# The down projection of a streaming encoder step with the tokens as the stationary operand: hi and lo parts for 128 tokens, f32 in four column groups for the last 32, and the final norm along the free axis

## The chip, the cores and the metric

The kernel runs on one Trainium2 chip, on 8 cores that share nothing while they run. Seven cores take 147 tokens each of a prompt of 1024 tokens, the eighth takes the 64 tokens of a sample with its caches. All run the same program on different data. The metric is the device time in microseconds (us) of the slowest core for one execution. TensorE is the matmul engine, VectorE (DVE), ScalarE (ACT) and GpSimd (POOL) do elementwise work, SyncE (SP) issues the DMA transfers.

## The reference

One layer: a modulated RMSNorm, three head groups in parallel (latent attention, retention, stick-breaking attention), an output projection, and then the channel sub-layer, which the change is about, and the final norm:

```python
x = x + g1 * mix
h = rmsnorm(x, p["g_norm2"][l]) * (1.0 + sc2) + sh2
up = h @ p["w_up"][l]                      # 1024 -> 2 x 2816
a, b = up[..., :D_FF], up[..., D_FF:]
a_ext = jnp.concatenate([prev, a], axis=1)
conv = p["conv_b"][l] + w[0] * a_ext[:, 0:L]
for j in range(1, CONV_W):                 # CONV_W = 3
    conv = conv + w[j] * a_ext[:, j:j + L]
y = (jax.nn.silu(conv) * b) @ p["w_down"][l]   # 2816 -> 1024
x = x + g2 * y                             # g2 comes from c: silu(c) @ w_ada + b_ada
y = rmsnorm(x, p["g_final"])
```

Everything is float32. The outputs are y and the new caches.

## The kernel before

Each engine's program is written out by hand. Two lists set the order: `USES` is TensorE's order of PSUM banks (name, bank, who reads it), `STAGES` the order of steps that ACT, DVE and POOL walk through; each takes from a step what is its own. Engines meet through counting semaphores, and an engine runs its instructions strictly in its list's order. Names of the table are `D` = 1024, `P` = 128, `KT` = 8, `FF` = 2816, `NF` = 22, `OWN` = 147 tokens of a core, `HALO` = 2, `Q` = 149.

Data is feature-major: features on the partitions, tokens along the free axis. A weight tile of 128x128 is the stationary operand, 147 or 149 tokens stream past it. The weights come in chunks of 128 x 1024 words (512 KB) through a ring of 19 slots (`raw_slots`); SP loads chunk i as soon as the chunk 19 places before it has been used. Two kinds of matmul occur. A plain f32 matmul leaves two MATMUL records in the trace. In the first stages (`project`, `three`) the operands are cut into a rounded part `hi` (ACT, a copy to float32r) and the rest `lo` (DVE, a subtraction); three float32r matmuls of one record each (hi hi, hi lo, lo hi) stand for one f32 matmul.

The stretches that matter here:

- `ada_rows` (L1623, early): per call 8 f32 matmuls of 128x32 stationary and 256 moving columns, which write to partitions 0, 32, 64 and 96 of one bank in turn, so that they lie in four column groups of the array. They stand between full-array float32r matmuls (L1646, L1650).
- `T1`/`T2` (L1719, `three`): the tokens are the stationary operand there, and float32r weights of 288 or 512 columns move.
- Output projection `wo`, residual `res`, norm sums `N2` (L1949), `h2` (ACT and DVE), then the up projection: `ua{f}`, `ub{f}` for f = 0..21 (L1961), 8 f32 matmuls each. Groups of three f share a bank. Per group ACT copies `ua` (`conv`), POOL sums the convolution, ACT takes Silu, and DVE multiplies with `ub` (`u`).
- `MC5` (L1699): 16 records that turn the sums of the gate g2 into a column of `mod`.
- Down projection `dn{d}.{p}` (L1580, in `plain`): for each of 8 blocks d of 128 output features, 22 f32 matmuls over `u`, in chunks of 8, 8 and 6; the first three blocks take their last chunk late, so that the last groups of `u` are ready.
- After each block: DVE adds gate times sum to `res` (L1558), ACT squares it (L1221) and scales it by `g_final` (L1222), POOL adds the squares up. At the end `FS` (L1947, L1949: ones times the squares) gives the sum over features, ACT makes its rstd (L1015, L1017), DVE and POOL multiply (L1564, L990), and SP stores y in three parts (L864).

## Time and profile before

| what | value |
|---|---|
| time, median of 2 runs | 486.51 us (486.0 to 487.03) |
| the profiled execution | 486.87 us, span 484.8 us (core 0) |
| spans of the 8 cores | 480.2 to 484.8 us |
| mean granted clock of TensorE, by core | 0.929 to 0.935 |
| TensorE busy with matmuls | 453.7 us (94% of the span), 2884 records |
| DVE, ACT, POOL busy | 196.7, 142.1, 126.1 us |
| DMA | 87.18 MB, mean 180 GB/s |

The profile shows one execution on its slowest core, in microseconds from the first instruction. The time of a run is a little over the span: 2.1 us lie outside of it. "Granted clock" is the share of 2.4 GHz that the chip let TensorE have: 1.00 is the upper level, 0.50 the lower one of 1.2 GHz, and in this trace 0.81 occurs as well. Matmuls overlap in the array, so the time of many of them is read from their starts, not from the duration of one.

### The profile page before, as it was taken

Reading aid. Unit: us, or ns where it says so; the run is one execution under the profiler, and the core shown is the slowest. Engines: PE = TensorE matmul, PEld = TensorE weight load, DVE = VectorE, ACT = ScalarE, POOL = GpSimd, SP = SyncE. Lnnn points to the kernel's source line nnn. Section 1 sums busy time; section 2 is a strip of 40 time slices with the busy share of each in tenths; the row PEclk is TensorE's granted clock in tenths of the full one; section 3 lists DMA queues with packets and bytes.
Section 4 is the critical chain, followed back from the end, with each engine's and each line's share of the span. In section 5 each row is a group of like instructions: output and inputs, shape, how many; then the busy total and the mean of one; then the engine's idle time right before and its main releaser. Section 6 shows DMA issues by size and latency. Waiting matters only on the chain.

```text
span 484.8 us, 7130 instructions; the slowest of 8 cores (480.2 to 484.8 us)
## 1 busy us (share of the span) xinstructions
PE 453.7 (94%) x2884; PEld 404.8 (84%) x2884; DVE 196.7 (41%) x307; ACT 142.1 (29%) x269; POOL 126.1 (26%) x230
## 2 busy tenths in 40 slices
PE   0588999999999999999999999789999999999995
PEld 0146777889898899797788899789999999999994
DVE  2525558873535533753677756220022220000001
ACT  2535546600000213444968611220000000011011
POOL 1200000195574701021221100205433455430001
PEclk9999999999999999999999999878888888888888
DMA  7999664438544496822000000999999897653001
GB/s 208 336 342 312 180 246 153 140 93 293 180 130 141 126 323 194 263 78 96 1 1 1 0 2 6 297 332 344 338 295 340 304 320 258 204 157 109 0 1 50
DMA packets 26991, 87.18 MB, mean 180 GB/s; under 512 B 3152, under 2 KB 4432, under 8 KB 26960
## 3 DMA queue, kind: packets, MB, share of 16 engines
q1 hardware_dynamic: 26960, 86.74, 55.1%
q8 instruction: 23, 0.38, 0.3%
q14 instruction: 8, 0.07, 0.1%
HBM read 85.35 MB, written 1.38 MB: 179 GB/s over the span
## 4 chain that ended last, share of the span: by engine, by line
PE 89%; DMA 3%; ACT 3%; DVE 2%; SPq 2%; issue 1%; DVEq 0%
PE psum L1961 22%; PE psum L1719 14%; PE psum L1580 14%; PE psum L1646 6%; PE psum L1588 5%; PE psum L1883 4%; PE psum L1914 3%; DMA ada_over_h<-in_ada 3%; PE psum L1650 3%; PE psum L1939 2%; PE psum L1623 2%; PE psum L1699 1%; PE psum L1857 1%; PE psum L1810 1%; PE psum L1862 1%; PE psum L1926 1%
## 5 line engine op out<-in xcount | busy, mean ns | idle before, releaser
L1961 PE MATMUL psum<-h,raw_weights_c 128*128 128x147 f32 (+1 forms) x512 | 79.7, 329 | 1.8 <-ACT h L1203 1.8
L1961 PEld LDWEIGHTS psum<-h,raw_weights_c 128*128 128x128 f32 x512 | 79.2, 225 | 2.1 <-issue 2.0
L1719 PE MATMUL psum<-weights_a,h_hi 128*128 128x288 f32 (+1 forms) x256 | 66.4, 348 | 0.0
L1719 PEld LDWEIGHTS psum<-weights_a,h_hi 128*128 128x128 f32 x256 | 44.1, 188 | 5.1 <-issue 0.5
L1719 PE MATMUL psum<-weights_a,h_lo 128*128 128x288 f32 (+1 forms) x128 | 44.0, 344 | 0.0
L1554 DVE TENSOR_TENSOR u<-psum,conv_sums 128x441 f32<-128x441 f32 (+1 forms) x8 | 4.6, 580 | 95.6 <-ACT conv_sums L1216 95.6
L1256 DVE SCALAR_TENSOR_TENSOR ada_sums<-ada_raw,silu_c,ada_sums 128x512 f32<-128x512 f32 x42 | 33.9, 849 | 18.6 <-DMA ada_raw<-in_ada 18.5
L1646 PE MATMUL psum<-h_hi,weights_a 128*128 128x512 f32 x128 | 37.1, 412 | 2.3 <-ACT h_hi L1072 2.3
L1580 PE MATMUL psum<-u,raw_weights_c 128*128 128x147 f32 x268 | 38.8, 314 | 0.0
L1580 PEld LDWEIGHTS psum<-u,raw_weights_c 128*128 128x128 f32 x268 | 38.6, 213 | 0.0
L880 POOL TENSOR_TENSOR rope_cos_part<-rope_inputs,rope_slots 128x128 f32<-128x128 f32 (+1 forms) x32 | 13.4, 438 | 95.7 <-ACT rope_inputs L1102 75.8
L1646 PEld LDWEIGHTS psum<-h_hi,weights_a 128*128 128x128 f32 x128 | 23.2, 192 | 11.7 <-issue 4.1
L980 POOL TENSOR_TENSOR residual_squares<-residual_squares 128x149 f32<-128x149 f32 (+1 forms) x12 | 5.5, 462 | 81.5 <-ACT residual_squares L1221 42.3
L1719 PEld LDWEIGHTS psum<-weights_a,h_lo 128*128 128x128 f32 x128 | 24.0, 188 | 2.6
L1596 PE MATMUL psum<-x_squares,ones 128*128 128x512 f32 x8 | 8.2, 1134 | 14.9 <-DVE x_squares L1281 14.9
L1883 PE MATMUL psum<-mla_queries,mla_keys 128*128 128x149 f32 x128 | 20.8, 299 | 1.0 <-DVE mla_probs L1475 0.8
L1558 DVE SCALAR_TENSOR_TENSOR residual<-psum,mod,residual 128x147 f32<-128x147 f32 x8 | 3.0, 372 | 45.9 <-PE psum L1580 45.9
L1883 PEld LDWEIGHTS psum<-mla_queries,mla_keys 128*128 128x128 f32 x128 | 17.5, 189 | 4.1 <-ACT mla_probs L1185 1.6
L1650 PE MATMUL psum<-h_lo,weights_a 128*128 128x512 f32 x64 | 20.3, 399 | 0.0
L1210 ACT ACTIVATE ffn_a<-psum 128x447 f32<-128x447 f32 (+1 forms) x8 | 4.1, 512 | 53.3 <-PE psum L1961 53.3
L929 POOL TENSOR_SCALAR ffn_a<-ffn_a,vectors 128x6 f32<-128x6 f32 (+1 forms) x8 | 2.5, 310 | 64.6 <-ACT ffn_a L1210 64.6
L1239 DVE TENSOR_TENSOR weights_a<-raw_weights_a,weights_a 128x1024 fp32r<-128x1024 f32 (+1 forms) x11 | 12.7, 1150 | 15.9 <-ACT weights_a L1010 15.9
(251 smaller groups left out, 813.4 us busy)
## 6 DMA issues: line engine op xcount, KB each, us to landing
raw_weights_c<-in_w SPq DMA_DIRECT2D x47, 512.0 KB, 10.9
raw_weights_a<-in_w SPq DMA_DIRECT2D x26, 512.0 KB, 8.3
ada_raw<-in_ada SPq DMA_DIRECT2D x26, 512.0 KB, 4.0
raw_weights_b<-in_w SPq DMA_DIRECT2D x17, 512.0 KB, 6.6
x_slots<-in_x SPq DMA_DIRECT2D x4, 1024.0 KB, 12.0
ada_over_h<-in_ada SPq DMA_DIRECT2D x8, 512.0 KB, 16.8
ada_late<-in_ada SPq DMA_DIRECT2D x8, 512.0 KB, 7.5
ada_over_weights<-in_ada SPq DMA_DIRECT2D x6, 512.0 KB, 16.5
```

What stands on the lines that cost most here:

```text
L880: pool.tensor_tensor(a4[:, :, a], x4[:, :, a], cos.unsqueeze(1).broadcast_to([P, heads, half]), ALU.mult)
L1239: dve.tensor_tensor(lo[:, 0:n], raw_slots[RAW[i][0]][:, 0:n], hi[:, 0:n].bitcast(F32), ALU.subtract)\
L1256: ins = dve.scalar_tensor_tensor(out=total, in0=w, scalar=silu_c[:, k:k + 1], in1=total, op0=ALU.mult, op1=ALU.add)
L1580: ins = pe.matmul(out, raw_slots[RAW[i][0]][:, P * k:P * k + P], moving(k), start=(first and k == 0), stop=(last and k == n - 1))
L1588: ins = pe.matmul(out, w, a, start=(first and k == 0 and j == 0), stop=(last and k == len(pairs) - 1 and j == 2))
L1623: ins = pe.matmul(bank(name)[at:at + 32, 0:2 * P], silu_c[:, k:k + 1].broadcast_to([P, 32]), w, start=(k < 4), stop=(k >= 4))
L1646: pe.matmul(bank(f"F{c}{t}"), w[:, P * t:P * t + P], h_hi[:, k, cols], start=(k == 0 and j == 0), stop=False)
L1650: ins = pe.matmul(bank(f"F{c}{t}"), hi[:, P * t:P * t + P], h_lo[:, k, cols], start=False, stop=(k == KT - 1))
L1719: ins = pe.matmul(dst, x[:, k, cols], weights(part, k), start=(k == 0 and j == 0), stop=(k == KT - 1 and j == 2))
L1883: ins = pe.matmul(out[:, Q * j:Q * j + Q], kT[:, h, P * t:P * t + P], qT[:, h], start=True, stop=True)
L1914: ins = pe.matmul(out[:, Q * j:Q * j + Q], w, probs[:, g % 2, t, j], start=(t == 0), stop=(t == NT - 1))
L1961: ins = pe.matmul(out[:, Q * j + at:Q * j + Q], w[:, P * k:P * k + P], hn[:, k, at:], start=(k == 0), stop=(k == KT - 1))
```

## The change

The down projection is turned round. `u` is the stationary operand, and w_down (chunk `dn{f}`: 128 features of `u` by all 1024 outputs) moves. Tokens 0 to 127 go through `down_own`: ACT writes `u_hi`, DVE `u_lo`, and each chunk is cut likewise into hi and lo in a ring of three places (`RING_C`, the step `split`); per f there are two halves of 512 outputs with three float32r matmuls each. The last 32 tokens (of which the first 13 repeat tokens of the first 128) go through `down_tail` as f32: per f four matmuls of 128x32 stationary (`u_tail`) and 256 moving columns, one for each quarter of the outputs, in four column groups of bank 7. The sums stand with tokens on partitions, so what belongs to a feature must become a row: `res` is transposed on TensorE (`rT0` to `rT2`) and copied by ACT (`res_turned`) after `N2`; the gate's bias is added on DVE, and `GR0`, `GR1` (ones times the sums) put the gate on all partitions, in the place of `MC5`; `g_final` is loaded as a row, and eight ACT copies (`gate_rows`) lay gate and `g_final` out for the quarters. The final sum of squares is an accumulation along the free axis on ACT; for the tail one matmul adds its four quarters.

ScalarE's order around the end of the up projection, before: `ffn_a` is the copy of `ua21`, `conv_sums` is Silu (groups 6 and 7).

```order
L1210 ACTIVATE ffn_a<-psum 128x149 [waits conv_summed,bank_filled]
L1216 ACTIVATE conv_sums<-conv_sums 128x441 [waits conv_summed]
L1216 ACTIVATE conv_sums<-conv_sums 128x147 [waits conv_summed]
L1218 ACT_TABLE_LOAD
L1221 ACTIVATE residual_squares<-residual 128x147 [waits bank_read_by_vector]
```
And ScalarE's order at the same place now, down to the fourth chunk's hi part (`weights_c`, the first of those that are not cut during the up projection):

```order
L1269 ACTIVATE ffn_a<-psum 128x149 [waits conv_summed,bank_filled]
L1069 ACTIVATE weights_c<-raw_weights_c 128x1024 [waits bank_filled,weights_loaded_16]
L1275 ACTIVATE conv_sums<-conv_sums 128x441 [waits conv_summed]
L1294 ACTIVATE u_tail<-conv_sums 128x96 [waits bank_read_by_vector]
L1295 ACTIVATE u_hi<-conv_sums 128x384
L1290 ACTIVATE gate_tail<-gate_row 32x256 [waits g_final_row_loaded,bank_read_by_vector]
L1290 ACTIVATE gate_tail<-gate_row 32x256 x3
L1290 ACTIVATE g_final_tail<-g_final_row 32x256 x4
L1275 ACTIVATE conv_sums<-conv_sums 128x147 [waits conv_summed]
L1277 ACT_TABLE_LOAD
L1294 ACTIVATE u_tail<-conv_sums 128x32 [waits bank_read_by_vector]
L1295 ACTIVATE u_hi<-conv_sums 128x128
L1069 ACTIVATE weights_c<-raw_weights_c 128x1024 [waits bank_filled,weights_loaded_17]
```
Between the two Silus there are now the cut of a chunk, the parts of group 6 and the eight gate copies, and Silu of group 7, a table load and the parts of group 7 stand ahead of the next chunk's copy.

TensorE's order from the last up matmul, before:

```order
L1961 MATMUL psum<-h,raw_weights_c 128x147 x7
L1699 MATMUL psum<-ones,ada_sums_late 128x1 [waits bank_read_by_scalar,ada_products_added]
L1699 MATMUL psum<-ones,ada_sums_late 128x1 x7
L1580 MATMUL psum<-u,raw_weights_c 128x147 [waits bank_read_by_vector,weights_loaded_14]
L1580 MATMUL psum<-u,raw_weights_c 128x147 x7
L1580 MATMUL psum<-u,raw_weights_c 128x147 [waits bank_read_by_vector,weights_loaded_15]
```
And TensorE's order there now (moving operand, then stationary; `ada_sums_late` is the gate):

```order
L2128 MATMUL psum<-h,raw_weights_c 128x147 x7
L2116 MATMUL psum<-ada_sums_late,ones 128x512 [waits bank_read_by_scalar,ada_products_added] x2
L1821 MATMUL psum<-raw_weights_c,u_tail 32x256 [waits weights_loaded_14,bank_read_by_scalar,u_tail_written]
L1821 MATMUL psum<-raw_weights_c,u_tail 32x256 x3
L1832 MATMUL psum<-weights_c,u_hi 128x512 [waits u_lo_written,weight_lo_written]
L1832 MATMUL psum<-weights_c,u_hi 128x512
L1832 MATMUL psum<-weights_c,u_lo 128x512
L1832 MATMUL psum<-weights_c,u_hi 128x512 [waits u_lo_written,weight_lo_written]
L1832 MATMUL psum<-weights_c,u_hi 128x512
L1832 MATMUL psum<-weights_c,u_lo 128x512
L1821 MATMUL psum<-raw_weights_c,u_tail 32x256 [waits u_tail_written,weights_loaded_15]
L1821 MATMUL psum<-raw_weights_c,u_tail 32x256 x3
```
Where 176 matmuls of one form followed each other, each chunk is now a round of four column-group matmuls and six full-array ones, which wait for `weight_lo_written`, DVE's part of the cut.

The core of the diff:

```diff
-    [f"u{x}{f}" for f in range(NF) for x in "ab"] + [f"dn{d}.{p}" for d, p in DOWN_ORDER]
+    [f"u{x}{f}" for f in range(NF) for x in "ab"] + [f"dn{f}" for f in range(NF)]
-SPLIT = [i for i, n in enumerate(CHUNK_NAMES) if n[0] in "FT" or n in ("uv", "uk")]
+SPLIT = [i for i, n in enumerate(CHUNK_NAMES) if n[0] in "FT" or n in ("uv", "uk") or n[:2] == "dn"]
-RING_A, RING_B = 7, 2
+RING_A, RING_B, RING_C = 7, 2, 3
+TAIL = 32
...
+        if f % 3 == 2 and f >= 5:
+            out += [("u_hi", f // 3 - 1), ("u_low", f // 3 - 1)]
...
+        if f in (17, 19, 21):
+            out += [("split", CH[f"dn{(f - 17) // 2}"])]
-    out += [("u", len(UP_GROUPS) - 2), ("mod", 5), ("u", len(UP_GROUPS) - 1)]
-    return out + [("down", d) for d in range(KT)] + [("final", 0)]
+    n = len(UP_GROUPS)
+    out += [("u", n - 2), ("u_hi", n - 2), ("u_low", n - 2), ("gate_rows", 0), ("u", n - 1), ("u_hi", n - 1),
+            ("u_low", n - 1)]
+    out += [("split", CH[f"dn{f}"]) for f in range(RING_C, NF)]
+    return out + [("down", part) for part in range(3)] + [("final", 0)]
...
-            for n, ks in enumerate(Y_PARTS):
-                sp.wait_ge(*((s_y, n + 1) if ks != Y_PARTS[-1] else (s_ypool, 1)))
-                sp.dma_start(O["y"][:, ks], y_out[:, ks]).then_inc(s_out, 16)
+            sp.wait_ge(s_yact, 1)
+            for j in range(4):
+                sp.dma_start(O["y"][P:OWN, 256 * j:256 * j + 256], y_tail[TAIL * j + TAIL - (OWN - P):TAIL * j + TAIL, :])\
+                    .then_inc(s_out, 16)
+            sp.wait_ge(s_y, 1)
+            sp.dma_start(O["y"][0:P, 512:D], y_row[:, 512:D]).then_inc(s_out, 16)
+            sp.wait_ge(s_yact, 2)
+            sp.dma_start(O["y"][0:P, 0:512], y_row[:, 0:512]).then_inc(s_out, 16)
...
+                if i >= CH["dn0"]:
+                    k = i - CH["dn0"]
+                    wait_filled(act, f"dn{k - RING_C}" if k >= RING_C else "SOUT")
                 act.activation(hi[:, 0:n], raw_slots[slot][:, 0:n], ACT.Copy).then_inc(s_whi, 1)
...
+                elif what == "gate_rows":
+                    wait_read(act, "GR1", "D")
+                    act.wait_ge(s_frow, 32)
+                    for tail, row in ((gate_tail, gate_row), (final_tail, final_row)):
+                        for j in range(4):
+                            rows = slice(TAIL * j, TAIL * j + TAIL)
+                            act.activation(tail[rows], row[rows, 256 * j:256 * j + 256], ACT.Copy).then_inc(s_tails, 1)
...
-                    dve.scalar_tensor_tensor(out=res[:, i, HALO:Q], in0=bank(n)[:, 0:OWN], scalar=mod[:, 40 + i:41 + i],
-                                             in1=res[:, i, HALO:Q], op0=ALU.mult, op1=ALU.add).then_inc(s_readD, 1)
+                    dve.tensor_tensor(t[:, cols], bank(n)[:, 0:cols.stop - cols.start], gate[:, cols], ALU.mult)\
+                        .then_inc(s_readD, 1)
+                    wait_read(dve, n, "D")
+                    dve.tensor_tensor(t[:, cols], t[:, cols], r[:, cols], ALU.add).then_inc(s_t, 1)
...
+            def down_tail(f):
+
+                slot, count, _ = RAW[CH[f"dn{f}"]]
+                pe.wait_ge(s_raw[slot], 16 * (count + 1))
+                pe.wait_ge(s_utail, f // 3 + 1)
+                for j in range(4):
+                    ins = pe.matmul(psum[TAIL * j:TAIL * j + TAIL, BANK_OF["dnB"], 0:256], u_tail[:, f],
+                                    raw_slots[slot][:, 256 * j:256 * j + 256], start=(f == 0), stop=(f == NF - 1))
+                return ins
+
+            def down_own(f, half):
+
+                wait_chunk(CH[f"dn{f}"])
+                pe.wait_ge(s_ulo, f // 3 + 1)
+                hi, lo = parts(CH[f"dn{f}"])
+                cols = slice(512 * half, 512 * half + 512)
+                for n, (a, w) in enumerate(((u_hi, hi), (u_hi, lo), (u_lo, hi))):
+                    ins = pe.matmul(bank(f"dnA{half}"), a[:, f], w[:, cols],
+                                    start=(f == 0 and n == 0), stop=(f == NF - 1 and n == 2))
+                return ins
...
+                    if name == "dnB":
+                        down_tail(NF - 2)
+                        down_tail(NF - 1).then_inc(s_full, 1)
+                        down_own(NF - 2, 0)
+                        down_own(NF - 1, 0).then_inc(s_full, 1)
+                        down_own(NF - 2, 1)
...
+                        down_own(NF - 1, 1).then_inc(s_full, 1)
+                    else:
...
+                        down_tail(f)
+                        down_own(f, 0)
+                        down_own(f, 1).then_inc(s_full, 1)
```

## Rows read from the trace of the kernel before

**Rows 1.** Chain of waits, from the second norm on: start, us, engine, tile, line.

```profile
313.95 0.60 PE psum L1949 x2
...
316.34 108.53 PE psum L1961 x704
...
424.88 2.00 PE psum L1699 x16
...
426.88 51.21 PE psum L1580 x352
...
478.12 0.38 DVE residual L1558
...
480.23 0.62 DVE y L1564
```
**Rows 2.** L1580 alone in three stretches: stretch, us, TensorE busy, weight loads, clock, DMA share, GB/s.

```profile
175.87:179.95 4.08, 4.08 (x32) 3.85 (x31) 1.00 0.97 303
...
454.00:464.00 10.00, 10.00 (x68) 10.00 (x68) 0.81 0.00 0
...
470.00:478.00 8.00, 8.00 (x65) 7.86 (x63) 1.00 0.00 0
```
**Rows 3.** Stretches, all engines: PE, weight loads, DVE, ACT, POOL busy, clock, DMA, GB/s.

```profile
132.45:141.12 8.67, 8.67 (x50) 7.70 (x50) 4.13 (x5) 0.41 (x1) 6.25 (x14) 1.00 0.63 186
...
306.00:308.00 2.00, 0.48 (x5) 0.26 (x3) 0.98 (x4) 1.34 (x5) 1.47 (x4) 0.83 0.82 256
...
318.00:320.00 2.00, 2.00 (x10) 2.00 (x10) 0.64 (x3) 1.59 (x2) 0.00 (x0) 0.50 1.00 346
...
440.00:443.00 3.00, 3.00 (x22) 3.00 (x22) 0.00 (x0) 0.00 (x0) 0.00 (x0) 0.81 0.45 146
...
443.00:446.00 3.00, 3.00 (x22) 3.00 (x22) 0.74 (x2) 1.09 (x4) 0.05 (x1) 0.81 0.00 0
...
466.00:468.00 2.00, 2.00 (x16) 2.00 (x15) 0.37 (x1) 0.64 (x2) 0.27 (x1) 0.83 0.03 8
```
**Rows 4.** Chain of waits, earlier pieces with column groups, float32r and transposes.

```profile
70.07 1.00 PE psum L1623 x16
...
71.06 1.58 PE psum L1646 x6
...
82.09 1.36 PE psum L1646 x6
...
89.58 1.72 PE psum L1596 x4
...
117.31 5.58 PE psum L1719 x24
...
243.59 0.83 PE psum L1891 x6
```
**Rows 5.** Groups by form: the column-group matmuls; busy us, mean ns, idle before.

```profile
L1623 PE MATMUL psum<-ada_over_weights,silu_c 128*32 128x256 f32 x48 | 3.2, 385 | 0.0
```
**Rows 6.** Timeline at the end of the up projection: start, us, what, idle before.

```profile
425.16 0.57 ACT L1216 ACTIVATE conv_sums<-conv_sums 128x441 f32<-128x441 f32 x1 [2.36 <-POOL conv_sums L948]
...
425.83 0.62 DVE L1554 TENSOR_TENSOR u<-psum,conv_sums 128x441 f32<-128x441 f32 x1 [13.77 <-ACT conv_sums L1216]
```
**Rows 7.** Groups by form, ACT and DVE; columns as in rows 5.

```profile
L1010 ACT ACTIVATE weights_a<-raw_weights_a 128x1024 fp32r<-128x1024 f32 x8 | 8.5, 1065 | 0.7 <-PE psum L1650 0.5 <-DMA raw_weights_a<-in_w 0.2
...
L1057 ACT ACTIVATE ada_rows<-psum 128x256 f32<-128x256 f32 x8 | 3.0, 374 | 5.2 <-PE psum L1623 5.2
...
L1218 ACT ACT_TABLE_LOAD x1 | 1.3, 1283 | 0.0
...
L1239 DVE TENSOR_TENSOR weights_a<-raw_weights_a,weights_a 128x1024 fp32r<-128x1024 f32 x8 | 9.8, 1224 | 13.1 <-ACT weights_a L1010 13.0
...
L1427 DVE COPY mla_values<-psum 128x512 f32<-128x512 f32 x4 | 2.8, 692 | 7.3 <-PE psum L1588 7.3
```
**Rows 8.** Timeline at the end of the program: the three stores of y.

```profile
480.88 1.90 SPq L864 DMA_DIRECT2D out_y<-y  x3
```

More of the change, by code:

```diff
@@ L220, in plan_uses @@
     use("N2", banks[1], "A")
+    for j in range(3):
+        use(f"rT{j}", 5 + j, "A")
     for g, fs in enumerate(UP_GROUPS):
@@ L224, in plan_uses @@
             use(f"ub{f}", 2 + g % 3, "D" if f == fs[-1] else "")
-    use("MC5", 0, "D")
-    for d, p in DOWN_ORDER:
-        use(f"dn{d}.{p}", 5 + d % 3, "D" if p == 2 else "")
+    for h in range(2):
+        use(f"GR{h}", h, "D")
+    for f in range(NF - 2):
+        use(f"dn{f}", 5, "")
+    use("dnB", 7, "D")
+    use("dnA0", 5, "D")
     use("FS", 0, "A")
+    use("dnA1", 6, "D")
     return out
@@ L289, in plan_stages @@
         out += [(what, at[0] if len(at) == 1 else at or 0)]
-    out += [("wo", d) for d in range(KT)] + [("h2", 0)]
+    out += [("wo", d) for d in range(KT)] + [("h2", 0), ("res_turned", 0)]
     for f in range(NF):
@@ L329, in ring_slot @@
 def ring_slot(i):
+    if i >= CH["dn0"]:
+        return 2, (i - CH["dn0"]) % RING_C
     return (0, i % RING_A) if i < FIRST_B else (1, ("uk", "uv").index(CHUNK_NAMES[i]))
@@ L766, in load_chunk @@
                 n, (slot, _, before) = chunk_size(i), RAW[i]
-                if before in SPLIT_NO:
+                if before is not None and before >= CH["dn0"]:
+                    wait_filled(sp, chunk_done_with(before))
+                    sp.wait_ge(s_wlo, SPLIT_NO[before] + 1)
+                elif before in SPLIT_NO:
                     sp.wait_ge(s_wlo, SPLIT_NO[before] + 1)
@@ L986, in _ @@
                     conv_sums(i)
-                elif what == "final":
-                    pool.wait_ge(s_rb, 7)
-                    ks = Y_PARTS[-1]
-                    pool.tensor_tensor(y_out[:, ks], y_out[:, ks], y_rstd(ks), ALU.mult).then_inc(s_ypool, 1)
+                elif what == "down" and i < 2:
+                    out, t, g = ((y_tail[:], sum_tail[:], final_tail[:]),
+                                 (y_row[:, 0:512], sum_row[:, 0:512], final_row[:, 0:512]))[i]
+                    pool.wait_ge(s_tails, 8)
+                    pool.wait_ge(s_t, i + 1)
+                    if i:
+                        pool.wait_ge(s_frow, 32)
+                        wait_filled(pool, "GR1")
+                        pool.wait_ge(s_tg, 1)
+                    pool.tensor_tensor(out, t, g, ALU.mult).then_inc(s_tg, 1)
         @block.scalar
@@ L1258, in ada @@
                     ins.then_inc(s_acc, 1)
+                if n == 6 * KT - 1:
+                    dve.wait_ge(s_acc, 64)
+                    for j in range(KT):
+                        cols = slice(P * j, P * j + P)
+                        dve.scalar_tensor_tensor(out=ada_acc_late[:, cols], in0=ident, scalar=v("b_ada", 5 * KT + j),
+                                                 in1=ada_acc_late[:, cols], op0=ALU.mult, op1=ALU.add).then_inc(s_acc, 1)
             def write_mod(g):
@@ L1553, in _ @@
                     src = bank(n)[:, 0:hs * Q].rearrange("p (f q) -> p f q", f=hs)[:, :, HALO:Q]
-                    dve.tensor_tensor(u[:, fs[0]:fs[0] + hs], src, conv[:, slot, 0:hs], ALU.mult).then_inc(s_readD, 1)
+                    dve.tensor_tensor(conv[:, slot, 0:hs], src, conv[:, slot, 0:hs], ALU.mult).then_inc(s_readD, 1)
+                elif what == "u_low":
+                    fs, slot = UP_GROUPS[i], i % 2
+                    dve.wait_ge(s_uhi, i + 1)
+                    wait_read(dve, f"ub{fs[-1]}", "D")
+                    cols = slice(fs[0], fs[-1] + 1)
+                    dve.tensor_tensor(u_lo[:, cols], conv[:, slot, 0:len(fs), 0:P], u_hi[:, cols].bitcast(F32),
+                                      ALU.subtract)\
+                        .then_inc(s_ulo, 1)
+                elif what == "gate_rows":
+                    for h in range(2):
+                        n = f"GR{h}"
+                        wait_filled(dve, n)
+                        dve.tensor_copy(gate_row[:, 512 * h:512 * h + 512], bank(n)).then_inc(s_readD, 1)
@@ L2004, in weight_chunks @@
         out += [columns(w_up, P * f, P), columns(w_up, FF + P * f, P)]
-    for d, p in DOWN_ORDER:
-        a, b = DOWN_PARTS[p]
-        out.append(columns(w_down[P * a:P * b], P * d, P))
+    out += [w_down[P * f:P * f + P] for f in range(NF)]
     stream = np.zeros((N_CHUNK, P, 1024), np.float32)
```

191 lines of the change are left out of this document (139 added, 52 removed).

## The prediction

> **What bounds the kernel now.** I read the chain of waits first. From the second norm on TensorE holds nearly all of it: the up projection from 316.34, MC5 for 2.00 us, then 51.21 us of the down projection from 426.88 to 478.1, 352 records without a gap; only after that do other engines stand in the chain, from DVE's last residual at 478.12 to its product for y at 480.23 [rows 1]. So the stage is bound by TensorE alone, and what counts is how long its matmuls follow each other. Next come L1580's own stretches, for the pitch: 68 records in 10.00 us at a granted clock of 0.81, so 0.147 us each, and 65 in 8.00 us at 1.00, 0.123 us; 32 of 149 columns took 4.08 us at 1.00 [rows 2]. The low clock makes the same work 1.19 times as long. A matmul has two records, so 176 of them cost 0.247 us each at 1.00, 0.294 at 0.81. Third, the clock: it is 1.00 (the 2.4 GHz level) while float32r matmuls run densely with transfers at a share of 0.63, it has fallen to 0.81 in part of 306 to 308, when the weights stream in and TensorE had been busy with f32, it drops to 0.50 (1.2 GHz) at 318, after a short idle stretch of TensorE, and it rises again within 466 to 468, with TensorE as busy as before. The last transfers of weights are seen in 440 to 443, none in 443 to 446 [rows 3]: the rise came some 25 us after them. About 41 of the stage's 51.2 us therefore ran at 0.81.
>
> **The change, part by part.** The profiled execution took 486.87 us (span 484.8 and 2.07 outside it), 0.36 above the median of the two runs; the sum is made against 486.87.
>
> Matmuls of the 128 tokens: 22 chunks x 2 halves x 3 = 132 float32r matmuls of 512 columns. With tokens stationary, 24 such in the T stage took 5.58 us, 0.2325 each at clock 1.00; six in the first stage took 1.36, 0.227 [rows 4]. I take 0.23, so 1.38 us per chunk.
>
> The tail: 22 rounds of four column-group matmuls of 256 columns. The row of ada_rows is this form: two rounds (16 records) in 1.00 us, and the six full-array matmuls behind them took 1.58 instead of 1.36 us [rows 4]. Its records last 385 ns on average [rows 5], 6.2 us if laid end to end, so the four groups do run side by side. A round costs 0.50 us and 0.22 more for going back to the whole array: 0.72 per chunk. A single round may carry more of its entry than half of two do; 0.8 is the upper bound, and 0.5, nothing for going back, the lower.
>
> Together 2.10 us per chunk at 1.00 and, by the 1.19 above, 2.50 at 0.81: for 22 chunks 46.2 or 55.0 us. The old form costs 43.5 or 51.7 at the same clocks. At an equal clock the new form is thus 2.7 to 3.3 us slower; cutting f32 into three saves, and the column groups with their switches take it back.
>
> Start of the stage: GR0 and GR1 are two f32 matmuls of 512 columns; two such took 1.72 us [rows 4], 2.05 at 0.81, against 2.00 for MC5: nothing. Chunks dn0 to dn2 are cut during the up projection. ScalarE and VectorE have room there (ACT's Silu of group 6 begins only at 425.16 because POOL ends then), and the new u_hi, u_tail and u_lo fall into idle time. But ScalarE's list puts eight gate copies and Silu of the last group ahead of dn3's cut. From the Silu at 425.16 and DVE's product that ends at 426.45 [rows 6]: two copies of group 6, 0.95; u_lo 0.6, to 428.0; two gate copies on DVE of 0.69 each, to 429.4; eight copies on ACT of at most 0.37, 3.0 in all; Silu 0.35, table load 1.28, two small copies 0.6, to 434.65; the cut itself 1.07 on ACT and 1.22 on DVE [rows 7]. So dn3's low part is there at 437.0. TensorE starts dn0 at 426.9 and has done three chunks and the fourth tail at 435.0 (0.81): it waits 2.0 us, 3.3 if the clock were 1.00, and as little as 0.5 if copies of 32 partitions cost half. Behind that wait stand all later matmuls. Then the cut is hidden: per chunk 1.07 on ACT and 1.22 on DVE, each under 2.10, and with three places in the ring about two chunks' time, over 4 us, for a chain of 2.3. Without that cover each chunk would cost 0.2 more, 4 us in all. SP passes the same 11.5 MB; the last three chunks wait for dn0 to dn2, which are done by 434.4, and land near 440.
>
> Start of the up projection: eight transposes (six took 0.83 [rows 4]) and two rounds of half the width, 1.1 + 0.7 = 1.8 us at 1.00, 2.2 at 0.81, between N2's end at 314.55 and the first up matmul at 316.34 [rows 1]: 1.8 us of idle time that hides them, or 0.4 are left over. Filling that idle time may also keep the clock from 0.50: 10 records per 2 us there against 16 [rows 3], a gain of 0.75 us for each 2 us, 1.3 for a stretch of 3.5. Between -1.3 and +0.4 I take 0, as I can't tell whether transposes keep the clock up.
>
> The end: before, 6.7 us pass from the last matmul to the end of the span. Now, behind the last matmul: DVE multiplies and adds 512 wide (2 x 0.69), but ACT is only then through with the first half's square, the tail's rstd and its scaling (about 1.9 us after the last matmul), squares the second half (0.6), makes the rstd (two steps of one column, 0.3 each), and scales (0.6): 3.8. SP meanwhile issues four small stores of the tail from 1.9 on; a store's issue takes 0.63 [rows 8], so it is free at 4.4, issues the two large ones by 5.7, and the last lands 2.0 later: 7.7. That is 1.0 more, 0.4 if small stores are issued faster, 2 at most.
>
> **The sum** hangs on when the clock rises. I let it come 25 us after the last transfer as before, so at 465. TensorE resumes at 437.0, ends dn3 at 438.6, has 18 chunks left: 26.4 us at 2.50 are 10.6 of them, 7.4 at 2.10 take 15.6, and 0.2 for the one-column matmul: the last ends at 480.8 instead of 478.1. That is +2.7, with +1.0 at the end: 486.87 + 3.7 = 490.6 us. If it rises 25 us after the f32 up matmuls end, near 452, since float32r ran at 1.00 beside transfers, the same sum gives 478.7 and 488.5.
>
> A rule of the Trainium skill bears on this. The rows show 0.81 beginning with TensorE and transfers busy together and ending with TensorE still busy [rows 3]. The Trainium skill's page "TensorE: Matmul & The Clock Gate", section "Part 1: The HAM clock gate", says that a peak-current limiter takes a die to 13/16 of the clock when several of its cores run dense matmuls and holds it there while the load lasts. The trace has that level, but not that rule alone: dense float32r, in a program that all cores run, went at 1.00, and the rise at 467 came under load. By the page the clock would stay down to the end, which is the first rival.
>
> **The rivals.** (1) The clock stays at 0.81 to the end: from 438.6 18 chunks take 45.0, the last matmul ends at 483.8, +5.7, and the time is 493.6; with a stretch of 0.50 after the wait at dn3 and the upper bounds of the ends, 496.5. For it: it fell in the same place on f32, and the tails are f32. Against it: it rose in before under full load. (2) float32r lets the clock up at once: 426.9 + 6.3, the wait to 437.0, then 1.4 + 37.8 + 0.2, end at 476.4, -1.7: 486.2; without the wait and with the up projection's 1.3 it is 481.6. For it: the T stage at 1.00 [rows 3]. Against it: TensorE's stage begins with the clock down and transfers still running. (3) The column groups run one after another, because each of the four reads its own quarter of one chunk: 1.5 us more per chunk, 33 us at 1.00 and some 36 in the mix, near 525. It decides as soon as only two or three overlap: a round then takes two turns, 0.5 us more, 11 in all, 501. Against it: the 6.2 us of records in 1.00 us [rows 4, 5].
>
> **How the numbers follow.** My forecast, the clock back between 452 and 468, gets 0.60 (488 to 492, likeliest 490.5); rival 1 0.17 (493 to 497); rival 2 0.15 (481.5 to 487); rival 3 or a cut that doesn't keep up 0.05; the rest, 0.03, a gain I don't see. The range 485 to 496 leaves out the lower part of rival 2, the top of rival 1 and rival 3. Two per cent, 9.7 us, is about what a measurement of this kernel tells from no change: below 476.8 is 0.04, above 496.2 is 0.10, between 0.86.
>
> **What would show it.** Right: rounds of 16 records per two chunks near 0.5 us, 0.23 us between the float32r starts, TensorE idle 1 to 3 us ahead of dn3's full-array matmuls with DVE as releaser, no other wait in the stage, about 54 us from dn0 to the last matmul, 7 to 8 us after it, the clock back near 465. Wrong: waits on the cut in every chunk, a clock of 1.00 from the start of the stage, or column-group records that don't overlap.

## The result, and the profile after

The changed kernel takes 491.96 us (median of 7 runs, 491.27 to 492.62) against 486.11 us of the kernel before (6 runs, 485.58 to 487.03): ratio 1.0119, 95% interval 1.0106 to 1.0132, so it is 5.85 us slower. That lies 1.5 us above the forecast of 490.5 and inside its range. The experiments ran on three other chips, where the two dies (cores 0 to 3 and 4 to 7) stood at different clocks in all executions but one, the kernel before included, so they have no intervals: medians of one chip are compared with the kernel before on the same chip, and stages at like clocks.

The profiled execution of the changed kernel spans 489.5 us on its slowest core (core 5; 487.1 to 489.5 over the cores). The chain of waits from the last groups of the up projection on, with the columns of [rows 1]:

```profile
421.00 1.83 POOL conv_sums L999
...
422.85 0.58 ACT conv_sums L1275
...
426.70 0.42 ACT gate_tail L1290
...
430.22 0.33 ACT conv_sums L1275
430.56 0.48 ACT L1277
...
432.29 0.96 ACT weights_c L1069
...
433.27 1.24 DVE weights_c L1335
...
434.55 2.93 PE psum L1832 x6
437.48 1.01 PE psum L1821 x8
438.49 2.53 PE psum L1832 x6
441.02 0.67 PE psum L1821 x8
441.68 1.79 PE psum L1832 x6
...
474.45 0.57 PE psum L1821 x8
475.01 1.58 PE psum L1832 x6
476.60 1.00 PE psum L1821 x16
477.60 1.60 PE psum L1832 x6
...
479.22 0.70 DVE sum_row L1683
...
484.00 0.72 ACT y_row L1320
```

Before, TensorE held this chain without a break from 316 to 478 [rows 1]. Now GpSimd, ScalarE and VectorE stand in it between the up and the down projection: the convolution of group 6 (421.00), its Silu, the eight copies (426.70 is the first of them), the parts of group 7, then the cut of dn3. From 441 on it is one round of the tail (L1821) and six matmuls of the 128 tokens (L1832) per chunk, without a wait: 0.67 + 1.79 = 2.46 us per chunk at a clock of 0.81, 0.57 + 1.58 = 2.15 at 1.00.

The view of TensorE's waits, the row of L1832 (released by; us in total, times, longest):

```profile
PE psum L1832 <- DVE weights_c L1335: 3.0, 1, 3.0
```

It is one wait in 22 chunks, ahead of dn3. Stretches with the clock, around that wait and at the two ends of the time at 0.81 (columns as in [rows 3]):

```profile
305.00:307.00 2.00, 2.00 (x18) 2.00 (x18) 1.66 (x6) 1.70 (x6) 0.89 (x2) 1.00 0.96 250
307.00:309.00 2.00, 2.00 (x16) 2.00 (x15) 0.37 (x1) 0.22 (x2) 1.44 (x3) 0.81 1.10 242
...
318.00:320.00 2.00, 2.00 (x15) 2.00 (x14) 0.00 (x0) 0.67 (x2) 0.00 (x0) 0.81 1.04 406
...
432.00:434.00 2.00, 0.00 (x0) 0.00 (x0) 1.03 (x2) 2.00 (x4) 0.00 (x0) 0.74 0.69 249
434.00:436.00 2.00, 1.45 (x4) 1.17 (x5) 2.00 (x3) 1.13 (x2) 0.00 (x0) 0.50 0.06 18
...
438.00:440.00 2.00, 2.00 (x12) 1.30 (x5) 1.23 (x1) 0.65 (x1) 0.00 (x0) 0.50 0.00 0
...
466.00:468.00 2.00, 2.00 (x17) 1.24 (x14) 1.17 (x1) 0.79 (x1) 0.00 (x0) 0.90 0.00 0
```

Two things changed place. The stretch at 0.50 at the start of the up projection (before, 318 to 320 in [rows 3]) is gone: 0.81 there now. A new one stands behind the wait, 434 to 440. On both sides it is 7 of 8 cores that have it; core 7 of the changed kernel has the same wait of 3.0 us and stays at 0.81. The rise is where it was, between 466 and 468.

By stage, medians over the 8 cores: the up projection, first to last matmul, 107.1 us (before 108.0); the down projection, first to last matmul, 56.4 (before 51.6); from there to the end of the span 9.1 (before 7.3). That is -0.9 + 4.8 + 1.8, and 0.2 for the gate's matmuls: +5.9, where the times differ by 5.85 and the median spans by 6.1.

At the end, the stores (timeline: start, us, engine, line) and the traffic behind them (stretches, columns as in [rows 3]):

```profile
482.81 1.60 SPq L910 DMA_DIRECT2D out_y<-y_tail  x4
484.58 0.36 SPq L913 DMA_DIRECT2D out_y<-y_row  x1
484.99 0.43 SPq L915 DMA_DIRECT2D out_y<-y_row  x1
```

```profile
485.40:486.40 1.00, 0.00 (x0) 0.00 (x0) 0.00 (x0) 0.00 (x0) 0.00 (x0) 0.50 0.78 289
486.40:487.40 1.00, 0.00 (x0) 0.00 (x0) 0.00 (x0) 0.00 (x0) 0.00 (x0) 0.50 0.60 227
487.80:488.70 0.90, 0.00 (x0) 0.00 (x0) 0.00 (x0) 0.00 (x0) 0.00 (x0) 0.50 0.07 27
```

The last store is issued 5.0 us after the last matmul began (480.40 to 485.42), just as before (477.79 to 482.78, [rows 8]). But it lands 4.1 us later instead of 2.0, and from 487.8 to 488.7 the DMA share is 0.07, about one engine of sixteen.

### The profile page after: what moved, and what is told of

It is laid out like the page before. It is cut to its first block, busy times and chain, and to the rows that moved or that the text cites. A ratio compares the mean times of both kernels' runs of the same rounds, so it can differ in the third digit from the quotient of the medians.

```text
span 489.5 us, 7226 instructions; the slowest of 8 cores (487.1 to 489.5 us)
## 1 busy us (share of the span) xinstructions
PE 456.4 (93%) x2850; PEld 382.7 (78%) x2850; DVE 232.7 (48%) x344; ACT 172.3 (35%) x313; POOL 130.0 (27%) x225
## 4 chain that ended last, share of the span: by engine, by line
PE 85%; ACT 5%; DMA 3%; DVE 2%; POOL 2%; SPq 2%; issue 1%; DVEq 0%; ACTq 0%
PE psum L2128 20%; PE psum L1868 14%; PE psum L1832 7%; PE psum L1774 6%; PE psum L1716 5%; PE psum L1708 4%; PE psum L2032 4%; PE psum L2063 3%; DMA ada_over_h<-in_ada 3%; PE psum L1778 3%; PE psum L2088 3%; PE psum L1821 2%; PE psum L1751 2%; PE psum L2006 1%; PE psum L1959 1%; PE psum L2011 1%
## 5 line engine op out<-in xcount | busy, mean ns | idle before, releaser
L2128 PE MATMUL psum<-h,raw_weights_c 128*128 128x147 f32 (+1 forms) x512 | 78.6, 326 | 0.1
L2128 PEld LDWEIGHTS psum<-h,raw_weights_c 128*128 128x128 f32 x512 | 78.0, 222 | 0.6 <-issue 0.4
L931 POOL TENSOR_TENSOR rope_cos_part<-rope_inputs,rope_slots 128x128 f32<-128x128 f32 (+1 forms) x32 | 14.6, 476 | 93.8 <-ACT rope_inputs L1161 75.6
L1832 PE MATMUL psum<-weights_c,u_hi 128*128 128x512 f32 x88 | 33.5, 466 | 3.0 <-DVE weights_c L1335 3.0
L1774 PEld LDWEIGHTS psum<-h_hi,weights_a 128*128 128x128 f32 x128 | 23.4, 194 | 11.8 <-issue 4.1
L1660 DVE TENSOR_TENSOR conv_sums<-psum,conv_sums 128x441 f32<-128x441 f32 (+1 forms) x8 | 4.6, 580 | 57.2 <-ACT conv_sums L1275 57.2
L1832 PEld LDWEIGHTS psum<-weights_c,u_hi 128*128 128x128 f32 x88 | 17.2, 218 | 15.6 <-issue 8.2
L1335 DVE TENSOR_TENSOR weights_c<-raw_weights_c,weights_c 128x1024 fp32r<-128x1024 f32 x16 | 20.5, 1286 | 18.3 <-ACT weights_c L1069 18.3
L1069 ACT ACTIVATE weights_c<-raw_weights_c 128x1024 fp32r<-128x1024 f32 x16 | 16.8, 1054 | 14.4 <-PE psum L1832 14.4
L1275 ACT ACTIVATE conv_sums<-conv_sums 128x441 f32<-128x441 f32 (+1 forms) x8 | 4.3, 541 | 43.5 <-POOL conv_sums L999 43.5
```

The costliest lines, as they stand in the source:

```text
L1069: act.activation(hi[:, 0:n], raw_slots[slot][:, 0:n], ACT.Copy).then_inc(s_whi, 1)
L1335: dve.tensor_tensor(lo[:, 0:n], raw_slots[RAW[i][0]][:, 0:n], hi[:, 0:n].bitcast(F32), ALU.subtract)\
L1774: pe.matmul(bank(f"F{c}{t}"), w[:, P * t:P * t + P], h_hi[:, k, cols], start=(k == 0 and j == 0), stop=False)
L1832: ins = pe.matmul(bank(f"dnA{half}"), a[:, f], w[:, cols], start=(f == 0 and n == 0), stop=(f == NF - 1 and n == 2))
L2128: ins = pe.matmul(out[:, Q * j + at:Q * j + Q], w[:, P * k:P * k + P], hn[:, k, at:], start=(k == 0), stop=(k == KT - 1))
```

## The experiments

Theory after the result: the per-chunk costs are as forecast, and three things at the edges make the rest: the wait at dn3 comes from what ScalarE's list puts ahead of that cut, the 0.50 stretch behind it comes from TensorE's idle time, and the end is late because of how the tail's stores use the DMA engines. Rivals: the copies only move the wait; the clock is set by the transfers; large stores land slowly by themselves.

**The gate copies moved behind later cuts.**

```diff
-    ("u_low", n - 2), ("gate_rows", 0), ("u", n - 1), ...
+    ("u_low", n - 2), ("u", n - 1), ...
     for f in range(RING_C, NF):
         out += [("split", CH[f"dn{f}"])]
+        if f in (6, 10):        # gate copies, copies of the final norm
+            out += [("gate_rows" if f == 6 else "final_rows", 0)]
```

> The changed kernel with the eight gate copies of ACT, and DVE's two, moved behind the cut of dn6 (four of g2) and dn10 (four of g_final); the rest is the same. Theory A: the copies ahead of dn3's cut make TensorE wait 3.0 us there, and that wait lets the granted clock fall to 0.50 for 3.4 us or more. Then no wait of over 0.5 us stands in the down projection, no core shows 0.50 near 434, dn0 to the last matmul takes 52.4 us instead of 56.4, and the time is 488.2 us (ratio to before 1.004). Theory B: the form itself (short column-group rounds) pulls the clock down there; then the 0.50 stays, only the wait goes, and the time is 489.3 (1.007). Theory C: the copies only make another chunk late (dn7 or dn11), the wait comes back there, and the time stays near 491.5 (1.011).

Measured: 495.96 us, 497.62 for the kernel before on that chip. TensorE's waits on core 5 of this kernel, from the end of the up projection on:

```profile
PE psum L1834 <- DVE weights_c L1337: 1.2, 2, 0.7
```

The long wait is gone, and two small ones have come, near dn3 and behind the copies; four copies in one place are 1.7 us, more than a cut's slack. The 0.50 stretch is gone on 6 of 8 cores; on cores 6 and 7, whose clock stood at 1.00, the first gap was still 2.2 us and 0.50 followed it. The Silu and the table load of group 7 stood ahead of the cut still.

The time itself, 0.997 of the kernel before where Theory A had 1.004, is no measure of the wait: the changed kernel did not run on this chip, and the clock differs as well. The whole down projection on core 0, first in the kernel before with the work of the next experiment added, then in this one:

```profile
434.24:484.18 49.94, 49.94 (x353) 49.94 (x353) 3.08 (x9) 6.05 (x16) 4.67 (x11) 0.87 0.18 56
434.55:483.29 48.74, 47.47 (x311) 27.04 (x310) 27.89 (x29) 26.02 (x35) 3.96 (x9) 0.99 0.15 42
```

On cores 0 to 3 of this chip the old form falls back to 0.81 three times in the stage, and the new one stays at 1.00 once it is there. No run separates what in the new form does that.

**The work at the start of the up projection, in the kernel before.**

```diff
+    if name == "ua0":            # behind the second norm's sums
+        for k in range(KT):
+            pe.transpose(psum[...], res[:, k, HALO:HALO + P], ident)
+        for k in range(2):
+            for j in range(4):
+                pe.matmul(psum[32 * j:32 * j + 32, 7, P * k:P * k + P], res[:, 2 * j + k, Q - 32:Q], ident, ...)
```

> The kernel before, with one part of the change alone: TensorE runs the transposes and the eight column-group matmuls of the residual between the second norm's sums and the first up matmul; nothing reads them. Theory A: they fill idle time of 1.8 us, cost nothing, and keep the clock from falling to 0.50 at the start of the up projection: no core shows 0.50 there, the up projection takes 107.1 us instead of 107.9 to 109.2, ratio 0.998 (485.1 us). Theory B: transposes don't keep the clock up, the 0.50 stays, and the ratio is 1.000 to 1.001.

Measured: 496.77 against 497.62. No core shows 0.50 at the start of the up projection, but no profile of the kernel before came from that chip. So both were run on another one.

> The kernel before, unchanged, for a profile of it from the same chip as the next three: ratio 1.00. As on the first chip: TensorE idle 1.8 us at the start of the up projection, a stretch at clock 0.50 behind it on most cores, 108 us from the first to the last up matmul where the clock is 0.81; the whole stage of the down projection without a gap, and 7.0 to 7.7 us from its last matmul to the end of the span.

> The kernel before with only the new work of the up start added: eight transposes of 128 tokens and eight column-group products ahead of the first up matmul, their results unused. Theory: they lie in idle time of TensorE, and by filling it they keep the clock from 0.50: no such stretch at the start, the up projection 1.1 us shorter, 485.0 where before has 486.1 (ratio 0.998). Rival 1: the idle time does not cause the stretch: ratio 1.00. Rival 2: the added work is not hidden: the first up matmul 1.8 us later, ratio 1.004.

Measured: 489.48 for the kernel before (490.66 in the runs beside it), 488.64 with the added work. Stretches at the start of the up projection, core 5 of the kernel before, then of the one with the work added:

```profile
312.00:314.00 2.00, 0.39 (x2) 0.14 (x2) 0.79 (x3) 1.09 (x3) 0.00 (x0) 0.81 0.97 293
314.00:316.00 2.00, 1.81 (x8) 1.84 (x9) 2.00 (x9) 1.15 (x4) 0.00 (x0) 0.56 0.95 317
316.00:318.00 2.00, 2.00 (x10) 2.00 (x10) 0.49 (x2) 1.44 (x2) 0.00 (x0) 0.53 0.90 330
```

```profile
312.00:314.00 2.00, 1.48 (x10) 1.23 (x10) 0.37 (x1) 0.72 (x3) 0.00 (x0) 0.81 1.00 320
314.00:316.00 2.00, 1.92 (x25) 1.43 (x24) 1.65 (x7) 1.16 (x3) 0.00 (x0) 0.81 1.08 305
316.00:318.00 2.00, 2.00 (x14) 1.79 (x13) 1.64 (x7) 1.52 (x3) 0.00 (x0) 0.81 0.85 254
```

In the first TensorE is busy for 0.39 of 2 us and the clock then drops to 0.50; 7 of 8 cores have such a stretch there. With the idle time filled, none has. On cores 0 to 3 the up projection takes 105.5 to 106.2 us instead of 106.5 to 107.1. The added work costs nothing and saves about 1 us in this stage.

**No tail rounds.** As the first experiment, without the column-group matmuls of dn1 to dn20.

```diff
 def down_tail(f):
+    if 0 < f < NF - 1:
+        return
```

> As gate_copies_late, with the column-group rounds of dn1 to dn20 left out, so the last 32 tokens' sums are of two chunks alone. It prices a round with its switches. Theory A: a chunk without its round takes six times 0.27 us at a clock of 0.81 (1.62) and 1.38 at 1.00 instead of 2.46 and 2.15, the cut of the weights (1.06 and 1.24) keeps up, and 20 chunks save 15.5 us: 472.7 (ratio 0.972). Theory B: without the rounds the cut or its ring of three places sets the pace, chunks take 2.0 or more, and only 5 to 8 us are saved (481.5). Theory C: with denser float32r work the clock rises earlier or later than 467; the trace shows it.

Measured: 491.49, 4.5 below the first experiment. Without rounds successive chunks start 1.36 to 1.49 us apart at clock 1.00, against 2.15 with them: a round and the way back cost 0.7 to 0.8 us. But 20 of them would be 14 or more, and the stage lost only 4.2 to 6.9 us; the rest went into waits for cuts and the lower clock behind them. TensorE's waits on core 5 of this kernel:

```profile
PE psum L1836 <- DVE weights_c L1337: 7.0, 3, 3.6
```

Behind such a gap the clock fell to 0.50, on every core. The rounds had been hiding the cuts.

**Transfers to the end.** As the first experiment, and SP loads dn3 to dn18 a second time into the same slots, 8 MB, once they are cut.

```diff
+for f in range(RING_C, NF - RING_C):
...
+    wait_filled(sp, f"dn{f}")
...
+    sp.dma_start(raw_slots[slot], I["w"][CH[f"dn{f}"]])
```

> As gate_copies_late, and SP loads the chunks dn3 to dn18 once more into their own slots, each as soon as it has been used, 8 MB that nobody reads, so that transfers run to the end of the down projection. Theory A: the clock rises some 25 us after the last transfers; then it stays at 0.81 to the end, no rise is seen before 476, and the time is 1.3 us over gate_copies_late. Theory B: the low clock lasts 160 to 164 us from its fall whatever is transferred, as in both traces so far (fall at 304 to 308, rise at 467 to 469); then it rises at 467 to 469 here too, and the time is that of gate_copies_late within 0.3 us.

Measured: 498.25 against 495.96. Two stretches of core 5 of this kernel:

```profile
430.00:435.00 5.00, 4.56 (x30) 2.56 (x29) 2.12 (x3) 4.52 (x7) 0.00 (x0) 1.00 0.85 218
445.00:450.00 5.00, 5.00 (x37) 2.71 (x30) 2.57 (x3) 2.79 (x3) 0.00 (x0) 1.00 0.80 256
```

The clock rose at 429.0 on this core and stayed at 1.00 beside 218 to 256 GB/s; without the transfers it rose at 427.4. On cores 4 to 7 the rise does not wait for their end. On cores 0 to 3, the die with the lower clock, 0.81 came back within 461 to 473 with the transfers and not without them, so they can matter where the clock is short. They are not needed for it: with the rounds left out and no transfers 0.81 came back on those cores too (466 to 478 on core 0). The rise as forecast, some 25 us after the last transfer, has no support in either die.

**The changed kernel twice more**, as the base on two chips.

> The changed kernel itself, as the base for the other runs of this chip. If this chip is as the first one: 492.0 us, 1.012 of the kernel before, TensorE idle 3.0 us ahead of dn3's own matmuls, a stretch at a granted clock of 0.50 right behind it on most cores, 56 us from the first to the last matmul of the down projection, 9.1 us from there to the end of the span.

> The changed kernel, unchanged, for the same chip as the other three. Ratio 1.011, as twice before (1.0119 and 1.0112); TensorE idle 3 to 5 us ahead of one chunk of the down projection, longer where its clock is higher by then, and a stretch at 0.50 right behind it; 9.1 us from the last matmul to the end.

Measured: 496.84 against 491.32 (1.011) and 495.46 against 490.66 (1.010). The wait ahead of dn3 is 3.8 us on core 5 in the first, since TensorE does dn0 to dn2 faster at clock 1.00, and on all 8 cores 0.50 follows it, in both.

**The copies spread.** One or two things behind each cut from dn3 on; the table load behind dn9.

```diff
+    beside = {3: [("u", n - 1), ("u_hi", n - 1), ("u_low", n - 1)], 4: [("gate_rows", 0)], 9: [("table", 0)]}
+    beside |= {5 + j: [("tail_copy", 2 * j), ("tail_copy", 2 * j + 1)] for j in range(4)}
     for f in range(RING_C, NF):
-        out += [("split", CH[f"dn{f}"])]
+        out += [("split", CH[f"dn{f}"])] + beside.get(f, [])
```

> The last up group, the eight gate and norm copies and the table load stand behind the cuts of dn3 to dn9, one or two at a time, where ScalarE has a second of room per chunk. Theory: the wait ahead of dn3 comes from ScalarE's list alone, and the stretch at clock 0.50 from that wait; then both are gone, 3.0 and 1.2 us: 487.8 us, 1.003 of before, no gap over 0.5 us in the stage. Rival 1: the 0.50 stretch comes without the wait too: 489.0. Rival 2: the copies only move the wait to where they stand now, as they did when all four stood behind one cut (two gaps of some 1 us there): 489 to 490 with two or three small gaps.

Measured: 491.25, where the changed kernel has 496.84 and the kernel before 491.32. Stretches around dn3, core 0 of the changed kernel on that chip, then of this one:

```profile
432.00:436.00 4.00, 0.47 (x8) 0.00 (x0) 1.59 (x3) 3.97 (x7) 0.00 (x0) 1.00 0.66 209
436.00:440.00 4.00, 3.71 (x15) 2.13 (x15) 2.51 (x3) 1.54 (x2) 0.00 (x0) 0.57 0.04 12
```

```profile
428.00:432.00 4.00, 4.00 (x28) 2.36 (x28) 1.74 (x3) 1.99 (x4) 2.46 (x5) 0.99 0.42 136
432.00:436.00 4.00, 4.00 (x28) 2.25 (x20) 2.85 (x6) 2.44 (x4) 0.00 (x0) 1.00 0.69 222
```

No gap above 0.4 us in the stage and no 0.50 in it, on any core; it takes 47.3 us instead of 52.7 (medians of 8 cores). That is 3.8 for the wait and 1.7 for the clock (3.4 us at half of it): the theory holds in both halves. In time the version is level with the kernel before, but not at a like clock: on the cores that stand at 1.00 all through the stage it takes 47.0 to 47.2 us (cores 1, 2, 4 and 7), and the old form 44.2 (cores 4 to 7 of the kernel before with the work added, on the first experiment's chip), so it is still 2.7 to 3.0 us longer.

**Tail stores of 16 rows** in place of 19, in the changed kernel.

```diff
-    sp.dma_start(O["y"][P:OWN, ...], y_tail[TAIL * j + TAIL - (OWN - P):TAIL * j + TAIL, :])
+    sp.dma_start(O["y"][OWN - 16:OWN, ...], y_tail[TAIL * j + TAIL - 16:TAIL * j + TAIL, :])
```

> The changed kernel with 16 instead of 19 rows in each of the four stores of the tail; the first three of its tokens are left out of the output. In the trace of the changed kernel the 76 packets of 1 KB of these stores start one after another, 42 ns apart, as on one engine, and the last 16 packets of the large stores come alone at the end, 80 ns apart. Theory: 19 rows go to a single DMA engine, 16 are spread over all, so the large stores wait behind nothing: the end is 1.2 us shorter, 490.8 us, 7.9 us from the last matmul to the end. Rival: the large stores take 3.5 us to land by themselves, for their 2 KB rows: the end stays at 9.1 us, 492.0.

Measured: 495.71 against 496.84, and from the last matmul to the end 7.5 us instead of 9.1 (medians of 8 cores). The last stretches of core 5:

```profile
479.00:480.00 1.00, 0.00 (x0) 0.00 (x0) 0.00 (x0) 0.00 (x0) 0.00 (x0) 0.50 0.97 369
480.00:480.60 0.60, 0.00 (x0) 0.00 (x0) 0.00 (x0) 0.00 (x0) 0.00 (x0) 0.50 0.66 249
480.60:481.40 0.80, 0.00 (x0) 0.00 (x0) 0.00 (x0) 0.00 (x0) 0.00 (x0) 0.50 0.00 0
```

The traffic ends at a high share, with no engine left alone behind it. So three rows less per store take 1.6 us off the end. The time fell by 1.1 us; on core 2, one of the slowest in both, the up projection began 1.4 us later in this run. In the changed kernel the 76 packets of these stores start one after another, 42 ns apart, from 483.6 to 487.4, and the last 16 of the large stores behind them. The Trainium skill's page "DMA: Bandwidth & Descriptors", section "Why a DMA increments its semaphore by 16 and not by 1", says that a copy is split over the largest number up to 16 that divides its outer size: 19 rows then use one engine, 16 rows all. The trace agrees: a share of 0.07 at the end with 19 rows, no such end with 16. The packets under 512 bytes fit as well, 36 with 19 rows and 96 with 16: one for each store and engine would be 4 + 2 x 16 and 6 x 16.

**The rounds in batches.** On top of the spread copies, the rounds of chunks 0 to 2 ahead of dn0, 3 to 12 behind dn5, 13 to 21 behind dn10; the tail's norm and stores move with them.

```diff
...
+    for g in {0: range(3), 6: range(3, 13)}.get(f, ()):
+        down_tail(g)
-    down_tail(f)
     down_own(f, 0)
...
```

> As copies_spread, and the tail rounds in three batches: chunks 0 to 2 ahead of dn0, 3 to 12 behind dn5, 13 to 21 behind dn10; the tail's norm and its stores then lie beside dn12 to dn20. Theory: the price of a single round is half switch, so rounds in a row cost 0.45 us each at clock 1.00 in place of 0.77 with its way back: 19 x 0.3 = 5.7 us; the end loses the tail's work on ScalarE, its stores on SP and what they hold up in the queues, 2.6 us: 487.8 - 5.7 - 2.6 = 479.5 us, 0.985 of before. Rival 1: a round costs 0.5 wherever it stands: 483.5. Rival 2: without a round between them, the cuts (1.07 on ScalarE, then 1.23 on VectorE, three places) don't keep up with 1.38 us per chunk: 0.2 us for each of 19 chunks, 483.3, and gaps released by VectorE.

Measured: 489.18 against 491.32, 0.996 and not 0.985. Rounds in a row are cheap, but TensorE now waits five times for cuts, and on 5 of 8 cores 0.50 follows the longest of these waits, 1.9 us. The last nine rounds in the timeline of core 7 (start, us, engine, line), then TensorE's waits on core 5:

```profile
443.38 4.09 PE L1827 MATMUL psum<-raw_weights_c,u_tail 128*32 128x256 f32 x72
```

```profile
PE psum L1838 <- DVE weights_c L1341: 4.8, 5, 1.9
```

4.09 / 9 = 0.45 us a round; alone it starts 0.57 ahead of the next form and makes that 0.2 longer. Rival 2 took the gain: in a batch the ring of cut chunks is full and ScalarE and VectorE stand still (4.6 and 4.4 us around the last one on core 7), and behind it they have no slack for the tail's work.

**The rounds in threes**, the other work one piece per cut, and the last sums without GpSimd beside them.

```diff
-    for g in {0: range(3), 6: range(3, 13)}.get(f, ()):
+    for g in {0: range(3), 3: range(3, 6), 6: range(6, 9), 9: range(9, 12), 12: range(12, 17)}.get(f, ()):
         down_tail(g)
...
```

> As rounds_in_batches, with the tail rounds of three chunks together (five at the end: ahead of dn0, dn3, dn6, dn9, dn12 and dn15), the copies one behind each cut from dn8 on, the parts of the last up group behind different cuts, and the product of the first half's norm on VectorE in place of GpSimd. The long batches left three gaps of 1.1 to 2.3 us in which TensorE waited for cuts that other work of ScalarE and VectorE held up. Theory: spread so, the gaps go (5.0 us), four more switches cost 0.3 each, and VectorE's last sum runs in 0.69 instead of 1.28 us: 0.9957 of before becomes 0.987, 479.8 where before has 486.1; no gap over 0.6 us in the stage. Rival: ScalarE and VectorE are short of time as such, and the gaps come back at other chunks: 0.993 to 0.998.

Measured: 483.69 (nine runs, 481.6 to 484.0) against 490.66 of the kernel before (489.3 to 498.7): 0.986, and 0.976 of the changed kernel beside it. TensorE's waits on core 5 of this kernel:

```profile
PE psum L1834 <- DVE weights_c L1337: 0.4, 1, 0.4
```

The stage takes 42.3 to 44.9 us and 7.0 to 7.3 follow it; in the kernel before on that chip 46.1 to 49.1 and 7.0 to 8.4. On this chip this version beats both kernels, but part of that is the clock: in the stage its mean on core 0 is 0.96, and 0.89 in the kernel before there. At like clocks, the stage at 1.00 throughout, core 5 of the kernel before with the work added, then core 6 of this one:

```profile
415.82:460.05 44.23, 44.23 (x354) 44.23 (x354) 3.60 (x10) 6.58 (x17) 6.04 (x16) 1.00 0.22 66
420.00:462.34 42.34, 41.90 (x310) 29.57 (x310) 27.47 (x29) 27.97 (x39) 4.50 (x12) 1.00 0.17 52
```

So the stage itself gains 1.9 us at a like clock, once its rounds stand together and its wait is gone; with single rounds it was 2.7 to 3.0 us behind. What the grouping, the spreading and the product on VectorE each gave is not separated, and on the first chip, where both kernels had 0.81 until 467, this version did not run.

## Why the prediction was right in its sum, and where it was wrong

- **Per chunk**, 2.10 and 2.50 us forecast, 2.15 and 2.46 measured. The six matmuls are as forecast; a round with its way back costs 0.78 (0.57 and 0.21) instead of 0.72, and leaving the rounds out gave 0.7 to 0.8. At 0.81 a chunk takes 1.14 times as long, not 1.19 as the old form, so the two misses have opposite signs. At an equal clock the new form was to be 2.7 to 3.3 us slower; with the copies spread it was 2.7 to 3.0. The Trainium skill's page "TensorEngine Tiling (Array Packing)", section "Key Properties", says that a change of the tiling mode drains the engine; the trace agrees, 1.58 us for six matmuls behind a round and 1.36 without one [rows 4].
- **The wait ahead of dn3** was the right mechanism, 3.0 us instead of 2.0. The mis-sized term is its start: "the new u_hi, u_tail and u_lo fall into idle time" and so did the cut of dn2, but not without cost. While VectorE cut dn2, GpSimd's last sum of group 6 (L999, at 421.00) took 1.82 us, 0.96 before; GpSimd's steps of that group took 6.84 us in all before and 7.98 now, and Silu waits for them. Timeline, the sum before, then the cut and the sum now:

```profile
424.16 0.96 POOL L948 TENSOR_TENSOR conv_sums<-conv_sums,conv_taps 128x441 f32<-128x441 f32 x1
...
420.33 1.67 DVE L1335 TENSOR_TENSOR weights_c<-raw_weights_c,weights_c 128x1024 fp32r<-128x1024 f32 x1 [4.41 <-ACT weights_c L1069]
...
421.00 1.82 POOL L999 TENSOR_TENSOR conv_sums<-conv_sums,conv_taps 128x441 f32<-128x441 f32 x1
```

On core 5 of the first experiment the cut fell beside the sum ahead of it: there that one took 1.98 us instead of 1.12, and the last one 0.96. So ScalarE's list began 1.1 us later against dn0 than I had it (0.6 ahead of dn0, not 1.7); from Silu to the end of the cut it then took 11.7 us, 11.8 forecast, in which the eight copies are 3.5 instead of 3.0 and smaller steps make that up.

- **0.50 behind the wait** stood in rival 1 alone; it belonged in the sum, as [rows 3] showed such a stretch behind idle time. It costs 1.3 us where it lasts 3.4 us, and 2.2 on the profiled core, where 5.9 us of it fall on matmuls.
- **The up projection's start**, "between -1.3 and +0.4 I take 0": it is -0.9. The transposes do keep the clock up; filling that idle time in the kernel before showed it.
- **The end**, +1.0 forecast, +1.8 measured. The failed term is "the last lands 2.0 later". SP was done 1.1 us sooner than I had it (a small store's issue takes 0.40, not 0.63), but the landing takes 4.1, because the four stores of 19 rows pile up on one DMA engine and the large ones wait there.
- **The clock's rise**, 465 forecast, 467.1 to 469.0 measured, came out near for a wrong reason. In this trace the last transfers of weights are seen at 434 to 436, not near 440, so by the rule "25 us after the last transfer" it had to rise at 459 to 461; and it rises beside transfers as well. From the fall to the rise 160 to 164 us pass on all cores of both kernels on the first chip; what ends the stretch stays open. By the Trainium skill's page "TensorE: Matmul & The Clock Gate", section "Part 1: The HAM clock gate", the reduced clock is held while the load lasts: the rise under an unchanged load, here and on the other chips, is not explained by that alone.
- **Rivals**: 2 (the clock up at once) did not come on the first chip; on the others the changed kernel had 1.00 in most of the stage and was slower by the same 1.0 to 1.1%, but that is another sum, with a longer wait (3.7 us and more) and with a kernel before whose stage ran at 0.89 to 0.95 in the one trace of it. 3 is refuted by the rounds of 0.45 us.

On the profiled core the sum reads so: the stage is 3.4 us longer than forecast (the wait 1.0, the clock at 0.50 2.2, the later rise 0.4, the chunks about -0.2), the end 1.0, the gate's matmuls 0.2; the up projection is 1.1 shorter, and it begins 2.3 earlier than on the core of before that the sum was made against (314.02, not 316.34; the cores lie between 311 and 316 in both traces). So +4.6 and -3.4, near the 1.0 by which the span of 489.5 exceeds the forecast's 488.5: the small distance of the total rests on misses that cancel, and of the change's own cost, 5.85 us, the forecast had 3.7.

## What to carry to other kernels

When a matmul stage gets a preparing step on other engines, look at the list of the engine that prepares, at the hand-over between stages: a wait there costs its length and then the clock behind it. A cheap small matmul between large ones pays for two switches; put a few together, but no more than the other engines' slack between them allows. Before storing a narrow tile, look at how many rows it has: in this kernel 16 rows spread over the DMA engines, and 19 went to one. And before two versions are called level or faster, compare the granted clock of the stage in both.

## What the runs showed of the hardware

- VectorE and GpSimd slow each other on large f32 tiles: VectorE's sum of 128x512 takes 0.69 us alone, 1.02 to 1.31 beside GpSimd's product (0.69 again in the last version, which took that product from GpSimd), and GpSimd's 128x441 sum 0.96 before, 1.82 beside VectorE's cut, which itself takes 1.67 instead of 1.23.
- The level 0.50 came behind idle stretches of TensorE of 1.8 us (start of the up projection) and of 1.9 us and more (cuts), on most cores but not on all, and was absent in the same places when they were filled. In the kernel before it also came within 2 us behind the one-column matmuls of MC5, on one core of its first trace and on three of the second. The level 0.81 came and went at other times on each chip, for the same kernel, and on the three later chips at other times on each die.
- Column-group rounds of f32, four times 128x32 by 256 columns, take 0.45 us each in a row at clock 1.00, and 0.57 alone, with 0.2 more on the six float32r matmuls behind them.
